# Neighbourhood attention: the row sums' reciprocals as a diagonal in the matmul that turns the probabilities

**Profiler page.** How to read it: one execution, slowest core, us unless ns; L and a number is a source line. 1 busy time by engine, 2 the same in 40 slices (tenths; PEclk the granted TensorE clock), 3 DMA queues, 4 the chain that set the end, 5 groups by cost and what they waited for, 6 DMA issues and landing times.

```text
span 2496.8 us, 45168 instructions
## 1 busy us (share of the span) xinstructions
PE 2429.2 (97%) x17925; PEld 1585.7 (64%) x17925; DVE 1400.4 (56%) x1953; ACT 1088.9 (44%) x1625; POOL 255.0 (10%) x255
## 2 busy tenths in 40 slices
PE   6999999998999999999999999999999999999999
PEld 4444445454544444444444558888888888878888
DVE  4556442467475553275543355367766765786774
ACT  4444323245354443254433331255545555565544
POOL 1124001005000000100002201021101000010001
PEclk9999999999999999999999999999999999999999
DMA  9896632330155563346643243236886676544674
GB/s 319 196 209 205 187 96 76 93 101 18 54 167 193 189 185 105 119 142 195 202 140 103 83 127 91 63 102 186 235 244 178 201 216 174 159 139 123 188 210 144
DMA packets 621662, 384.20 MB, mean 154 GB/s; under 512 B 11212, under 2 KB 580913, under 8 KB 621417
## 3 DMA queue, kind: packets, MB, share of 16 engines
q1 hardware_dynamic: 617000, 370.06, 49.8%
q0 software_dynamic: 4112, 11.44, 3.0%
q10 hardware_dynamic: 432, 1.04, 0.1%
HBM read 381.41 MB, written 1.08 MB: 153 GB/s over the span
## 4 chain that ended last, share of the span: by engine, by line
PE 88%; DVE 7%; DMA 2%; ACT 1%; issue 1%; SPq 1%; DVEq 0%; ACTq 0%
PE PS L723 24%; PE PS L725 24%; PE PS L724 24%; DVE WL L1757 2%; DMA arena<-in_w_mod 2%; PE PS L740 2%; PE PS L741 2%; PE PS L742 2%; PE PS L640 1%; DVE arena L2017 1%; PE PS L1113 1%; DVE XL L2023 1%; PE PS L1077 1%; PE PS L1103 1%; PE PS L999 1%
## 5 line engine op out<-in xcount | busy, mean ns | idle before, releaser
L723 PE MATMUL PS<-XH,WH 128*128 128x512 f16 (+2 forms) x2912 | 939.0, 322 | 15.6 <-DVE XL L2023 8.7
L725 PE MATMUL PS<-XH,WL 128*128 128x512 f16 (+2 forms) x2912 | 938.1, 322 | 0.0
L724 PE MATMUL PS<-XL,WH 128*128 128x512 f16 (+2 forms) x2912 | 938.0, 322 | 0.0
L1247 ACT ACTIVATE WH<-W 128x1024 f16<-128x1024 f32 (+1 forms) x520 | 557.1, 1108 | 665.9 <-PE PS L725 574.4
L1757 DVE SCALAR_TENSOR_TENSOR WL<-W,WH 128x1024 f16<-128x1024 f32 (+1 forms) x520 | 670.4, 1319 | 235.2 <-ACT WH L1247 234.8
L723 PEld LDWEIGHTS PS<-XH,WH 128*128 128x128 f16 x2912 | 285.3, 98 | 205.0 <-DVE XL L2023 18.1
L725 PEld LDWEIGHTS PS<-XH,WL 128*128 128x128 f16 x2912 | 285.2, 98 | 177.5 <-issue 1.6
L724 PEld LDWEIGHTS PS<-XL,WH 128*128 128x128 f16 x2912 | 285.2, 98 | 170.2 <-issue 1.3
L723 PE MATMUL PS<-arena,WH 128*128 128x256 f16 (+1 forms) x1184 | 378.9, 320 | 1.9 <-DVE WL L1757 1.9
L725 PE MATMUL PS<-arena,WL 128*128 128x256 f16 (+1 forms) x1184 | 378.9, 320 | 0.0
L724 PE MATMUL PS<-arena,WH 128*128 128x256 f16 (+1 forms) x1184 | 378.9, 320 | 0.0
(11 more groups left out here) (299 smaller groups left out, 2106.8 us busy)
## 6 DMA issues: line engine op xcount, KB each, us to landing
arena<-in_w_mod SPq DMA_DIRECT2D x72, 1024.0 KB, 8.1
W<-in_ffn_a_in SPq DMA_DIRECT2D x88, 512.0 KB, 5.1
W<-in_ffn_b_in SPq DMA_DIRECT2D x88, 512.0 KB, 4.7
W<-in_w_ffn_gu SPq DMA_DIRECT2D x88, 512.0 KB, 4.2
W<-in_ret_in SPq DMA_DIRECT2D x48, 512.0 KB, 4.6
W<-in_ffn_a_out SPq DMA_DIRECT2D x32, 704.0 KB, 5.8
W<-in_ffn_b_out SPq DMA_DIRECT2D x32, 704.0 KB, 5.7
W<-in_w_ffn_down SPq DMA_DIRECT2D x32, 704.0 KB, 6.0
```

Source lines behind the costliest of these rows:

```text
L723: mm(dst, wh, xh, start=(kp == 0 and c == 0), stop=False, skip_group_check=True)
L724: mm(dst, wh, xl, start=False, stop=False, skip_group_check=True)
L725: return mm(dst, wl, xh, start=False, stop=(kp == g["parts"] - 1 and c == kc - 1), skip_group_check=True)
L1247: return act.activation(dst, src, ACT.Copy, scale=scale)
```

**Timings so far.**

- median of 3 runs: 2501.44 us (2500.12 to 2501.73)
- the profiled execution: 2498.6 us, its span 2496.8 us
- TensorE busy: 2429.2 us (97%), 17925 matmuls
- VectorE busy: 1400.4 us (56%)
- ScalarE busy: 1088.9 us (44%)
- GpSimd busy: 255.0 us (10%)
- the attention stage, first score to the next stage's first matmul: 589.67 to 640.60 us
- matmuls of `na_turn`: 96, of 128 weights x 128 columns

**Reference program.**

```python
s = jnp.concatenate([s_win, s_ctx], axis=-1)      # latent queries: masked window + all context keys
p = jax.nn.softmax(s, axis=-1).astype(v.dtype)    # exp(s - max) / row sum
out = p_win @ v_win + p_ctx @ v_ctx
# context queries: dense softmax attention over the context keys
```

**Change tried.** VectorE no longer scales the probabilities. It writes `eye` times the reciprocal row sums, a 128x128 diagonal for each head and query tile, into a new area of SBUF (8 diagonals in two slots). TensorE multiplies each 128x128 square of unscaled probabilities, as the weights, by that diagonal instead of transposing it by the identity: the product is the turned square with its columns scaled. Before VectorE writes a diagonal's slot again it waits until the unit two before has been turned.

```diff
+        na_diag = area(19968, 8, P)
...
                     for i in range(4):
                         at = i if part == 0 else 2 * (i % 2) + i // 2
-                        ins = turn(PS[:, 2 + h, P * at:P * at + P], na_p[:, 2 * (u % 2) + h, P * i:P * i + P], eye)
+                        diag = na_diag[:, 4 * (u % 2) + 2 * h + (i // 2 if part else 0), :]
+                        ins = mm(PS[:, 2 + h, P * at:P * at + P], na_p[:, 2 * (u % 2) + h, P * i:P * i + P], diag, start=True, stop=True,
+                                 skip_group_check=True)
                     ins.then_inc(na_turned, 1)
...
             def na_weigh(u):
-                part, hp, tiles = NA_UNITS[u]
-                n, w = BOTH // len(tiles), len(tiles)
+                w = len(NA_UNITS[u][2])
                 for h in range(2):
                     at = na_at + NA_EXPS[u] + h * w
                     dve.wait_ge(na_probs, NA_EXPS[u] + (h + 1) * w)
                     link(dve.reciprocal(stats[:, 2, at:at + w], stats[:, 1, at:at + w]))
+                    if u >= 2:
+                        dve.wait_ge(na_turned, 2 * (u - 2) + h + 1)
                     for j in range(w):
-                        part_p = na_p[:, 2 * (u % 2) + h, n * j:n * j + n]
-                        ins = ts(part_p, part_p, stats[:, 2, at + j:at + j + 1], None, ALU.mult)
+                        ins = ts(na_diag[:, 4 * (u % 2) + 2 * h + j, :], eye, stats[:, 2, at + j:at + j + 1], None, ALU.mult)
                     ins.then_inc(na_normed, 1)
```

**Effect.** The kernel needs nearly the same time, 0.21% more.

The changed kernel takes 2506.3 us (median of 12 runs; 2501.1 before, median of 12): 1.0021 of the time before, 95% interval 1.0013 to 1.0029, or 3 to 7 us slower. The two profiled executions lie closer together, 2500.1 us of span against 2496.8. Single executions of one kernel differ by more than that ahead of the stage, where both kernels are the same: the stage begins at 587.80 us in one record of the changed kernel and at 593.34 in another. Behind the stage, from its end to the last instruction, both records of the kernel before take 1856.2 us and both of the changed kernel 1857.2. So the stage's shift is found again at the end.

A forecast was written before the change was run, and what follows sets the result against it. VectorE was taken to bound the latent iterations and TensorE iterations 9 and 10, with TensorE setting the latent pace after the change. The terms, 0.9 - 0.3 + 1.8 + 2.1 = 4.5 us, gave 2505.9 us; 8 in 10 for 2501.5 to 2510.

The forecast's parts named there:

- VectorE's part: Latent units: narrower writes still wait for GpSimd's products; VectorE alone goes from 4.05 to 3.7 to 3.9 us a unit.
- The added wait: Before writing a diagonal VectorE waits for turn(u-2), which is done two turns earlier, so the wait costs nothing.
- The records: TensorE: a turning shows one MATMUL record, a float32 product two, so 8 more records a unit and 192 in all.
- The price of a product: TensorE: eight products cost 0.89 us more than eight turnings, between 0.82 and 1.00; a gapless iteration goes from 3.11 to 4.00.
- the latent ones: Iterations 3 to 8 of TensorE's loop: 24.29 us become 24.0 at TensorE's pace, 0.3 earlier.
- iterations 9 and 10: Iterations in which TensorE has no gap to hide the products' cost: 2 x 0.9 = 1.8 us later.
- The emptying pipeline: From 628.65 us on, each step waits for the one before: units 9, 10 and 11 together 2.1 us later.
- The start: Unit 0, where the clock falls to 0.50: its products at partly half speed take 2.8 us against 1.91, 0.9 later.
- The sum: Whole attention stage: 0.9 - 0.3 + 1.8 + 2.1 = 4.5 us later, carried whole to the end, median 2505.9 us.
- slip by a further product: Latent units: a VectorE write misses a GpSimd product's end and waits for another; 3.0 us more, 2508.9 us; chance 13%.
- a product costs no more than a turning: TensorE's iteration stays at 3.11 us; the kernel takes 2499.9 us, or 2495.8 if writes slip between GpSimd's products; chance 8%.
- it costs four times as much: By the skill's float32 factor, eight products cost 3.1 us more in every iteration: 29 us, 2530 us; chance 2%.

The follow-up runs named there:

- by the identity: Kernel before, with VectorE still scaling the probabilities, but TensorE multiplying them by the identity as a float32 product instead of turning them: 2507.7 us, 1.0031 of the time before.

**Why the prediction was right, step by step.**

- *VectorE's part* held: 3.7 to 3.9 us a unit predicted, 3.8 measured with TensorE's half left out. The reason held too: beside a product the write ends with the product (1.11 us), and without one it takes 0.29.
- *The added wait* cost nothing: no idle time of VectorE after the change is put down to turning. The reason given was one turn out: in TensorE's order score(u+1) stands directly behind turn(u-2), and turn(u-1) comes after it. That is still enough, since VectorE waits for score(u+1) before it reaches weigh(u). *The records* doubled as read.
- *The price of a product*: 0.89 taken, 0.96 measured (1.98 - 1.02), inside 0.82 to 1.00. What follows from it is a little larger than predicted: an iteration 4.07 and not 4.00, the latent ones +0.1 and not -0.3 (in the two records without a fall of the clock at the start it is -0.3, 24.40 against 24.71), iterations 9 and 10 +1.9 and not +1.8. (In those two VectorE, busy 6.04 us, was closer behind TensorE than the ScalarE that the prediction names, 5.86; after the change it is busy 5.00.)
- *The emptying pipeline*: +2.1 predicted, +2.5 measured. The 2.1 has a slip of addition in it: 1.98 and half of 1.09 are 2.53, not 2.6, and with it the three units come to +1.9. The step from products to values is 2.74 us in each of them. Of the 0.21 over 2.53, 0.07 are the price of the products, 0.05 the copy (0.60 and not half of 1.09), and the rest the hand-overs between the engines (640.11 to 640.15, 640.75 to 640.80), which the sum left out.
- *The start* is where the sum was wrong in the profiled execution: +0.9 predicted, -0.3 found, since the clock did not fall there. The prediction had taken the fall as part of the kernel. In the records with a fall, products cost about what it said: 9.34 to 9.39 us against 8.47 to 8.64 with turning. Without one they cost 0.1 (8.14 against 8.02).
- *The sum* of 4.5 us was 4.2 in the profiled stage, and that it came so close is in part luck: the start came out 1.2 us under its term and the three other terms 0.9 over theirs. With the fall in both it is 5.4 (56.35, by the identity, less 50.93). The medians say 5.2, just above the 5.0 that a measurement can tell from no change, where I had put 45% against 51%; they hold an unknown mixture of executions with and without a fall.
- *The rivals.* VectorE did not slip by a further product: in the unit with a rest shown above its second write began at 608.98, inside one product, and ended with it. With TensorE's half left out, the two latent steps shown, 3.80 and 3.81 us, show no slip either. That a product costs no more than a turning, and that it costs four times as much, both fall with 1.98 against 1.02 us, a factor of 1.94. The Trainium skill's factor of 4 for float32 in transpose mode (TensorE: Matmul & The Clock Gate, Terms) does not show in the time of these 128-column groups.

How many of a kernel's executions have the fall at the stage's start, and what brings it, stays open: in four of the ten records the clock stays at 1.00 there, in six it falls, and the kernel before has one of each. So how much of the medians' 5.2 us belongs to the fall stays open too.

**What to carry to other kernels.**

When a multiplication is folded into a matmul, price the matmul by the nearest group of the same shape in the trace, records and all, and ask which engine has time where: this one bought VectorE 0.25 us a unit for 0.96 of TensorE, which had 0.94 free in a latent unit (4.05 less 3.11) and none in the others. Where a short instruction waits for another engine's long one, as here, making it narrower saves only the streaming; moving it to an engine with idle time (here ScalarE, 0.73 us beside GpSimd's products) saves the wait. Cut a stage at fixed instructions and compare the pieces: changes of 1 us are exact there while the whole program varies by several.

**What the runs showed of the hardware that I had not expected.**

The granted clock at one and the same place differs from execution to execution of the same program: 0.80 over the start in one record of the kernel before, 1.00 in the other, after the same idle of TensorE:

```profile
594.41 1.89 PE L1030 MATMUL PS<-arena 64*128 64x512 f32 x4 [2.75 <-ACT arena L1557]
```

```profile
594.83 1.13 PE L1030 MATMUL PS<-arena 64*128 64x512 f32 x4 [2.74 <-ACT arena L1557]
```

The fall goes with about 0.5 us with turnings behind it (8.47 against 8.02) and 1.2 with products (9.34 to 9.39 in three kernels with them against 8.14 in the changed one). The kernel before alone shows both outcomes, so the change isn't needed for either; the changed kernel's two records are both without a fall, and whether it ever has one they don't show.
